# The last stage of a decoder block: adds moved to GpSimd, the scaling to ScalarE, four accumulators instead of two

## The chip, the cores and the metric

The kernel runs on one core of one Trainium2 chip. The metric is the device time of one execution in microseconds, given as the median of several runs. The median of three runs of the kernel before is 1976.53 us (1976.44 to 1977.82).

## What is computed

One decoder layer over 1024 tokens of width 1024: a mixer (gated delta rule and short convolution, merged by gates), and then a mixture of 32 experts of which each token uses two. The change touches only what stands behind the experts:

```
x   = x + gt2 * moe(h)                      # gt2: one row of 1024 numbers, per sequence
out = rmsnorm(x, normf_g)                   # x * rsqrt(mean(x*x) + eps) * normf_g
```

`moe(h)` of a token is the sum of its two experts' rows, each times that expert's weight.

## The kernel before

Programs for the five engines are written out one by one and synchronised by counting semaphores. There is no scheduler: what stands first in an engine's program is issued first, and a wait holds everything behind it on that engine.

In the last stage the 1024 tokens are eight tiles of 128 tokens (partitions) by 1024 columns, TT = 8. For each tile n:

- SyncE loads the two expert rows of each token from DRAM into `y_t` (1 MB for a tile).
- TensorE forms the weighted sum in PSUM: for each half of 512 columns two products with `turn_w`, a diagonal matrix of the weights. Four pairs of PSUM banks are in use, so a product for tile n waits for VectorE to have read tile n-4.
- VectorE multiplies the sum in PSUM by the row `gt2_row` into an accumulator `y_acc` (L2613; two halves at L2606 for tile 0), and adds `x1`, the layer's input to the experts, from SBUF (L2616; L2609 for tile 0).
- ScalarE squares `y_acc` with a sum over the row (L1726), and takes the root of the mean (L1729).
- VectorE takes the reciprocal of the root, a column of 128 numbers (L2620), and in one instruction multiplies `y_acc` by it and by the norm's row `nf_row` into `res` (L2625).
- ScalarE's queue stores `res` (L1722). The very last half tile is stored from SyncE's queue (L1266).

`y_acc` and `res` have two buffers each. VectorE's program is skewed by one tile: product and add of tile n, then reciprocal and last multiplication of tile n-1. ScalarE's is skewed likewise: square and root of tile n, then the store of tile n-1. GpSimd has nothing to do here; its program ends with the scatters of the experts' rows (L917).

Among the semaphores, `y_summed` counts TensorE's tiles, `acc_step` VectorE's products and adds, `x1_squared` and `x1_root` ScalarE's squares and roots, `x1_inv` the reciprocals, `res_done` the finished tiles and `res_out` the landed stores of the two `res` buffers.

Of the kernel before, what the change touches and what calls it, by code (L numbers as in the profile page):

```python
# [5 lines left out]
ALU = mybir.AluOpType  # L6
ACT = mybir.ActivationFunctionType
# [5 lines left out]
P = 128  # L13
HALF = 512
# [35 lines left out]
def decoder_block(nc, x, c, w_ada, b_ada, norm1_g, w_in, conv_qkv_w, a_log, dt_bias, onorm_g, w_proj_a,  # L50
                  conv_sc_w, w_proj_b, w_out, norm2_g, w_group, b_group, w_expert, b_expert, w1, w3, w2,
                  normf_g, out):
    _, T, D = x.shape
    KD = D // P
    TT = T // P
# [17 lines left out]
    LEVELS = [32, 64]  # L73
# [37 lines left out]
    def at(name, shape, dt=F32):  # L111

        n = 4
        for s in shape[1:]:
            n *= s
        t = nc.alloc_sbuf_tensor_at(name, shape, dt, offset=top[0])
        top[0] += (n + 31) // 32 * 32
        return t
# [203 lines left out]
    x1 = at("x1", [P, TT, D])  # L322
# [95 lines left out]
    gt2_row = at("gt2_row", [P, D])  # L418
    nf_row = at("nf_row", [P, D])
# [10 lines left out]
    assert top[0] <= R2  # L430
    top[0] = R2
    turn_w = at("turn_w", [P, TOP_K, TT, P])
    y_acc = at("y_acc", [P, 2, D])
    y_sq = at("y_sq", [P, D])
    res = at("res", [P, 2, D])
    stat3 = at("stat3", [P, 3, TT])
# [3 lines left out]
    with ctx:  # L440
# [3 lines left out]
        ps = ctx.enter_context(nc.psum_tensor("ps", [P, 8, HALF], F32))  # L444
# [167 lines left out]
        def tile_arrivals(n):  # L612

            return 16 * (n // 4) + (320 if n % 4 < 2 else 64)

        def past(n):
            return n + 1
# [166 lines left out]
        def _(pool):  # L784
# [147 lines left out]
            def over_pool(b, s, j):  # L932
                gather(b, s)
                scatter(b, s)
            over_blocks(pool, over_pool)

        @block.sync
        def _(sp):
# [332 lines left out]
        def _(act):  # L1271
# [444 lines left out]
            for n in range(TT):  # L1716
                for k in range(TOP_K):
                    act.activation(turn_w[:, k, n], ident[:], ACT.Copy, scale=wts[:, k, n:n + 1]).then_inc(w_turned, 1)

            def store(n, cols):  # L1720
                act.wait_ge(res_done, n + 1)
                act.dma_start(out[0, n * P:(n + 1) * P, cols], res[:, n % 2, cols]).then_inc(res_out[n % 2], 16)  # L1722

            for n in range(TT):
                act.wait_ge(acc_step, 2 * n + 4)
                act.activation(y_sq[:], y_acc[:, n % 2], ACT.Square, accum_out=stat3[:, 0, n:n + 1])\  # L1726
                   .then_inc(x1_squared, 1)
                act.wait_ge(x1_squared, TT + n + 1)
                act.activation(stat3[:, 1, n:n + 1], stat3[:, 0, n:n + 1], ACT.Sqrt, bias=eps_col[:], scale=1.0 / D)\  # L1729
                   .then_inc(x1_root, 1)  # L1730
                if n >= 1:
                    store(n - 1, slice(0, D))
            store(TT - 1, slice(0, HALF))

        @block.vector
        def _(dve):
# [855 lines left out]
            over_blocks(dve, over_dve)  # L2592

            dve.wait_ge(rows_in, 16 * 10)
            for n in range(TT + 1):
                if n < TT:
                    s = n % 2

                    if n >= 2:
                        dve.wait_ge(res_done, n - 1)  # L2600
                        dve.wait_ge(x1_squared, TT + n - 1)
                    if n == 0:
                        for half in range(2):
                            cols = slice(half * HALF, (half + 1) * HALF)
                            dve.wait_ge(y_summed, half + 1)
                            dve.tensor_tensor(y_acc[:, 0, cols], ps[:, half], gt2_row[:, cols], ALU.mult)\  # L2606
                               .then_inc(acc_step, 1)
                            dve.wait_ge(acc_step, 2 * half + 1)
                            dve.tensor_tensor(y_acc[:, 0, cols], y_acc[:, 0, cols], x1[:, 0, cols], ALU.add)\  # L2609
                               .then_inc(acc_step, 1)  # L2610
                    else:
                        dve.wait_ge(y_summed, n + 2)
                        dve.tensor_tensor(y_acc[:, s], ps[:, 2 * (n % 4):2 * (n % 4) + 2].rearrange("p b d -> p (b d)"),  # L2613
                                          gt2_row[:], ALU.mult).then_inc(acc_step, 1)
                        dve.wait_ge(acc_step, 2 * n + 3)
                        dve.tensor_tensor(y_acc[:, s], y_acc[:, s], x1[:, n], ALU.add).then_inc(acc_step, 1)  # L2616
                if n >= 1:
                    m = n - 1
                    dve.wait_ge(x1_root, TT + m + 1)
                    dve.reciprocal(stat3[:, 2, m:m + 1], stat3[:, 1, m:m + 1]).then_inc(x1_inv, 1)  # L2620
                    dve.wait_ge(x1_inv, TT + m + 1)
                    if m >= 2:
                        dve.wait_ge(res_out[m % 2], 16 * (m // 2))
                    for cols in (slice(0, D),) if m < TT - 1 else (slice(0, HALF), slice(HALF, D)):
                        dve.scalar_tensor_tensor(out=res[:, m % 2, cols], in0=y_acc[:, m % 2, cols],  # L2625
                                                 scalar=stat3[:, 2, m:m + 1], in1=nf_row[:, cols],
                                                 op0=ALU.mult, op1=ALU.mult).then_inc(res_done, 1)

        @block.tensor
        def _(pe):  # L2630
# [603 lines left out]
            for n in range(TT):  # L3234
# [1 line left out]
                if n:  # L3236
                    pe.wait_ge(tile_in[n % 4], tile_arrivals(n))
                if n >= 4:
                    pe.wait_ge(acc_step, 2 * (n - 4) + 3)
                for half in range(2):  # L3240
                    if n == 0:
                        pe.wait_ge((first_half_in, tile_in[0])[half], (16, tile_arrivals(0))[half])
# [35 lines left out]
```

## Time and profile before

| | us |
|---|---|
| median of the runs (3) | 1976.53 |
| the profiled execution, its own time | 1979.88 |
| its span, first to last instruction | 1977.9 |
| TensorE busy | 1908.4 |
| VectorE busy | 1473.9 |
| ScalarE busy | 982.2 |
| GpSimd busy | 314.5 |

The profiled execution took 3.35 us longer than the median of the runs, and its own time is 1.98 us more than its span. Over the whole span TensorE is busiest (96%), but that is an average over all stages. The last stage, from the first load of `y_t` at 1930.4 us on, makes up the last 47.5 us of the span, and it has limits of its own. Engines are named PE (TensorE), PEld (its weight load), DVE (VectorE), ACT (ScalarE), POOL (GpSimd) and SP (SyncE); ACTq and SPq are the places where those two issue DMAs.

### The profile page before, as it was taken

To read this page: it belongs to the slowest core of one execution; us is meant where nothing else is said; L and a number is where in the kernel's file an instruction comes from. 1 tells how busy PE (TensorE), PEld (TensorE's weight loads), DVE (VectorE), ACT (ScalarE), POOL (GpSimd) and SP (SyncE) were. 2 spreads that over 40 slices of the span, in tenths; PEclk is the share of its full clock that TensorE was granted. 3 is DMA by queue.
4 is the path that set the end of the run, shared out by engine and by line. 5 is a ranking of instruction groups with operands and counts; after the bars stand their busy time and mean duration, and the time that the engine had idled before them with its cause. 6 is when DMAs were issued, how large, how long until landed. Compare 5 with 4: busy or idle time off the path is not lost.

```text
span 1977.9 us, 28478 instructions
## 1 busy us (share of the span) xinstructions
PE 1908.4 (96%) x9519; PEld 1584.6 (80%) x9519; DVE 1473.9 (75%) x1966; ACT 982.2 (50%) x1354; POOL 314.5 (16%) x243
## 2 busy tenths in 40 slices
PE   5999999999999999999999899998999999999996
PEld 5778888778888888888888787876888888888883
DVE  6966676676756858658577455677999999999996
ACT  5343223301453544535535343125888788788863
POOL 0332323001102101021011000001222222222210
PEclk7999999999999999999999999998999999999998
DMA  8133223687132222222232678437999999999966
GB/s 301 32 82 103 68 80 106 213 294 248 40 106 72 70 75 77 80 70 71 84 93 59 206 266 262 140 143 280 372 383 383 382 380 381 386 387 383 400 252 257
DMA packets 225500, 398.93 MB, mean 202 GB/s; under 512 B 50805, under 2 KB 163878, under 8 KB 199974
## 3 DMA queue, kind: packets, MB, share of 16 engines
q1 hardware_dynamic: 205254, 342.28, 49.8%
q10 hardware_dynamic: 10976, 39.15, 5.1%
q0 software_dynamic: 9216, 16.80, 2.2%
q8 instruction: 32, 0.52, 0.1%
q14 instruction: 22, 0.18, 0.0%
HBM read 356.89 MB, written 58.06 MB: 210 GB/s over the span
## 4 chain that ended last, share of the span: by engine, by line
PE 70%; DVE 13%; DMA 6%; ACT 5%; issue 5%; SPq 1%; ACTq 0%; DVEq 0%; POOL 0%; POOLq 0%
PE ps L3152 17%; PE ps L2756 13%; PE ps L769 12%; PE ps L3196 9%; PE ps L3047 4%; PE ps L2786 3%; PE ps L3138 1%; DVE vv L2019 1%; DMA inv_rows<-inv_d 1%; DMA so_lo<-o_lo_d 1%; DMA inv_d<-sub_x 1%; PE ps L2950 1%; PE ps L2980 1%; PE ps L3176 1%; PE ps L2994 1%
## 5 line engine op out<-in xcount | busy, mean ns | idle before, releaser
L637 DVE TENSOR_TENSOR mw_lo<-mw_raw,mw_hi 128x2048 fp32r<-128x2048 f32 x192 | 436.9, 2290 | 44.0 <-ACT mw_hi L632 43.8
L632 ACT ACTIVATE mw_hi<-mw_raw 128x2048 fp32r<-128x2048 f32 x192 | 368.1, 1919 | 116.2 <-PE ps L3152 67.0
L769 PE MATMUL ps<-h_hi,w_lo 128*128 128x512 f32 x704 | 287.9, 409 | 3.0 <-ACT mod_rows L1447 1.3
L769 PE MATMUL ps<-h_hi,w_hi 128*128 128x512 f32 x704 | 275.5, 391 | 0.0
L769 PE MATMUL ps<-h_lo,w_hi 128*128 128x512 f32 x704 | 274.9, 391 | 0.0
L3152 PE MATMUL ps<-mw_hi,xT_lo 128*128 128x512 f32 x512 | 203.9, 398 | 3.1 <-DVE xT_lo L2525 2.3
L3152 PE MATMUL ps<-mw_hi,xT_hi 128*128 128x512 f32 x512 | 201.1, 393 | 0.0
L3152 PE MATMUL ps<-mw_lo,xT_hi 128*128 128x512 f32 x512 | 200.3, 391 | 0.0
L769 PEld LDWEIGHTS ps<-h_hi,w_hi 128*128 128x128 f32 x704 | 132.6, 188 | 28.4
L769 PEld LDWEIGHTS ps<-h_hi,w_lo 128*128 128x128 f32 x704 | 133.0, 189 | 26.6 <-ACT conv_in L1454 1.8
L769 PEld LDWEIGHTS ps<-h_lo,w_hi 128*128 128x128 f32 x704 | 133.2, 189 | 22.3
L909 POOL DMA_INDIRECT xg<-h_d,tok_now x32 | 80.8, 2524 | 292.8 <-DVE tok_now L2515 276.3
L3152 PEld LDWEIGHTS ps<-mw_hi,xT_lo 128*128 128x128 f32 x512 | 96.8, 189 | 23.3 <-DVE xT_lo L2525 2.9
L3152 PEld LDWEIGHTS ps<-mw_hi,xT_hi 128*128 128x128 f32 x512 | 96.7, 189 | 21.0
L3152 PEld LDWEIGHTS ps<-mw_lo,xT_hi 128*128 128x128 f32 x512 | 96.9, 189 | 19.3
L698 ACT ACTIVATE w_hi<-w_raw 128x1024 fp32r<-128x1024 f32 x60 | 62.1, 1050 | 93.3 <-DMA w_raw<-in_w_proj_b_dram 59.6
L874 POOL TENSOR_TENSOR X<-inv_rows,sub_mask 128x128 f32<-128x128 f32 x64 | 49.2, 804 | 335.2 <-DMA inv_rows<-inv_d 335.2
L1856 DVE TENSOR_TENSOR comb<-ps,comb 128x512 f32<-128x512 f32 x98 | 66.4, 689 | 47.0 <-PE ps L2756 43.9
L3196 PE MATMUL ps<-mw_hi,hidT_lo 128*128 128x512 f32 x248 | 99.2, 400 | 0.0
L703 DVE TENSOR_TENSOR w_lo<-w_raw,w_hi 128x1024 fp32r<-128x1024 f32 x60 | 74.1, 1236 | 30.3 <-ACT w_hi L698 29.0
L3196 PE MATMUL ps<-mw_lo,hidT_hi 128*128 128x512 f32 x248 | 96.7, 390 | 0.0
L3196 PE MATMUL ps<-mw_hi,hidT_hi 128*128 128x512 f32 x248 | 96.6, 390 | 0.0
(436 smaller groups left out, 4042.4 us busy)
## 6 DMA issues: line engine op xcount, KB each, us to landing
mw_raw<-in_w_dram SPq DMA_DIRECT2D x192, 1024.0 KB, 8.2
w_raw<-in_w_in_dram SPq DMA_DIRECT2D x44, 512.0 KB, 5.0
ada_h<-in_w_ada_dram SPq DMA_DIRECT2D x32, 512.0 KB, 6.0
pair_w<-in_w_in_dram SPq DMA_DIRECT2D x28, 512.0 KB, 4.8
y_t<-y_d SPq DMA_DIRECT2D x7, 1024.0 KB, 10.1
ada_sc<-in_w_ada_dram SPq DMA_DIRECT2D x4, 1024.0 KB, 8.7
s_d<-sc_acc ACTq DMA_DIRECT2D x8, 512.0 KB, 5.5
gate_b_d<-gate_sig ACTq DMA_DIRECT2D x8, 512.0 KB, 5.0
```

The costliest lines, as they stand in the source:

```text
L632: act.activation(mw_hi[off % NSPLIT][:], mw_raw[off % NRAW][:], ACT.Copy).then_inc(mw_hi_done, 1)
L637: dve.tensor_tensor(mw_lo[off % NSPLIT][:], mw_raw[off % NRAW][:], mw_hi[off % NSPLIT][:], ALU.subtract).then_inc(mw_lo_done, 1)
L698: act.activation(w_hi[:, t["slot"]], w_raw[:, t["slot"]], ACT.Copy).then_inc(w_hi_done, 1)
L703: dve.tensor_tensor(w_lo[:, t["slot"]], w_raw[:, t["slot"]], w_hi[:, t["slot"]], ALU.subtract).then_inc(w_lo_done, 1)
L769: last = pe.matmul(dst, lhs[:, s, k], rhs[:, k, cols], start=(k == 0 and part == 0), stop=(k == KD - 1 and part == 2))
L909: pool.indirect_dma_start(xg[:, s], None, h2_d, bass.IndirectOffsetOnAxis(tok_now[:, s:s + 1], axis=0), bounds_check=T - 1, oob_is_err=Fal ...
L1856: dve.tensor_tensor(out[:], ps[:, bank], other[:], ALU.add).then_inc(combined, 1)
L2756: last = pe.matmul(ps[:, bank], (op_lo, op_hi, op_hi)[part][o][:, k], moving((0, 1, 0)[part], k), start=(k == 0 and part == 0), stop=(k == ...
L2786: last = pe.matmul(ps[:, 2 + 2 * p + half], (w_lo, w_hi, w_hi)[part][:, s, k], (s_hi, s_lo, s_hi)[part][k][:, cols], start=(k == 0 and par ...
L3047: last = pe.matmul(ps[:, 2 * s + half], lhs, rhs[:, k, half * HALF:(half + 1) * HALF], start=(k == 0 and part == 0), stop=(k == KD - 1 and ...
L3152: last = pe.matmul(dst, lhs[:, k0 + k], rhs[:, cols], start=(first and k == 0 and part == 0), stop=(final and k == 3 and part == 2))
L3196: last = pe.matmul(ps[:, bank + half], lhs[:, 2 * part + f], rhs[:, cols], start=(part == 0 and f == 0 and n == 0), stop=(part == 1 and f ...
```

## The change

GpSimd adds `x1` for tiles 1 to 5 (`BY_POOL`). VectorE still adds for tiles 0, 6 and 7. ScalarE gets a new instruction for each tile, `scale_y`, which multiplies the accumulator in place by the reciprocal column. VectorE's last instruction then multiplies only by `nf_row` (`finish`). There are four accumulators. VectorE's program is skewed further: product of tile n (`weigh`), reciprocal of tile n-1 (`invert`), last multiplication of tile n-3 (`finish`). ScalarE's program for tile n is: square and root of n, scaling of n-1, store of n-2. The number of `res` buffers stays two, and TensorE's and SyncE's programs differ only in the numbers that they wait for.

```diff
--- before.py
+++ after.py
@@ -430,7 +430,8 @@
     assert top[0] <= R2
     top[0] = R2
     turn_w = at("turn_w", [P, TOP_K, TT, P])
-    y_acc = at("y_acc", [P, 2, D])
+    y_acc = at("y_acc", [P, 4, D])
+    BY_POOL = range(1, 6)
     y_sq = at("y_sq", [P, D])
     res = at("res", [P, 2, D])
     stat3 = at("stat3", [P, 3, TT])
@@ -613,6 +614,10 @@
 
             return 16 * (n // 4) + (320 if n % 4 < 2 else 64)
 
+        def weighed(n):
+
+            return 4 + n + max(0, n - len(BY_POOL) - 1)
+
         def past(n):
             return n + 1
 
@@ -933,6 +938,10 @@
                 gather(b, s)
                 scatter(b, s)
             over_blocks(pool, over_pool)
+
+            for n in BY_POOL:
+                pool.wait_ge(acc_step, weighed(n))
+                pool.tensor_tensor(y_acc[:, n % 4], y_acc[:, n % 4], x1[:, n], ALU.add).then_inc(pool_step, 1)
 
         @block.sync
         def _(sp):
@@ -1717,19 +1726,30 @@
                 for k in range(TOP_K):
                     act.activation(turn_w[:, k, n], ident[:], ACT.Copy, scale=wts[:, k, n:n + 1]).then_inc(w_turned, 1)
 
+            def scale_y(n):
+                act.wait_ge(x1_inv, TT + n + 1)
+                act.activation(y_acc[:, n % 4], y_acc[:, n % 4], ACT.Copy, scale=stat3[:, 2, n:n + 1]).then_inc(x1_root, 1)
+
             def store(n, cols):
                 act.wait_ge(res_done, n + 1)
                 act.dma_start(out[0, n * P:(n + 1) * P, cols], res[:, n % 2, cols]).then_inc(res_out[n % 2], 16)
 
             for n in range(TT):
-                act.wait_ge(acc_step, 2 * n + 4)
-                act.activation(y_sq[:], y_acc[:, n % 2], ACT.Square, accum_out=stat3[:, 0, n:n + 1])\
+                if n in BY_POOL:
+                    act.wait_ge(pool_step, 9 + len(LEVELS) + n)
+                else:
+                    act.wait_ge(acc_step, weighed(n) + (1 if n else 0))
+                act.activation(y_sq[:], y_acc[:, n % 4], ACT.Square, accum_out=stat3[:, 0, n:n + 1])\
                    .then_inc(x1_squared, 1)
                 act.wait_ge(x1_squared, TT + n + 1)
                 act.activation(stat3[:, 1, n:n + 1], stat3[:, 0, n:n + 1], ACT.Sqrt, bias=eps_col[:], scale=1.0 / D)\
                    .then_inc(x1_root, 1)
                 if n >= 1:
-                    store(n - 1, slice(0, D))
+                    scale_y(n - 1)
+                if n >= 2:
+                    store(n - 2, slice(0, D))
+            scale_y(TT - 1)
+            store(TT - 2, slice(0, D))
             store(TT - 1, slice(0, HALF))
 
         @block.vector
@@ -2592,39 +2612,55 @@
             over_blocks(dve, over_dve)
 
             dve.wait_ge(rows_in, 16 * 10)
-            for n in range(TT + 1):
-                if n < TT:
-                    s = n % 2
-
-                    if n >= 2:
-                        dve.wait_ge(res_done, n - 1)
-                        dve.wait_ge(x1_squared, TT + n - 1)
-                    if n == 0:
-                        for half in range(2):
-                            cols = slice(half * HALF, (half + 1) * HALF)
-                            dve.wait_ge(y_summed, half + 1)
-                            dve.tensor_tensor(y_acc[:, 0, cols], ps[:, half], gt2_row[:, cols], ALU.mult)\
-                               .then_inc(acc_step, 1)
-                            dve.wait_ge(acc_step, 2 * half + 1)
-                            dve.tensor_tensor(y_acc[:, 0, cols], y_acc[:, 0, cols], x1[:, 0, cols], ALU.add)\
-                               .then_inc(acc_step, 1)
-                    else:
-                        dve.wait_ge(y_summed, n + 2)
-                        dve.tensor_tensor(y_acc[:, s], ps[:, 2 * (n % 4):2 * (n % 4) + 2].rearrange("p b d -> p (b d)"),
-                                          gt2_row[:], ALU.mult).then_inc(acc_step, 1)
-                        dve.wait_ge(acc_step, 2 * n + 3)
-                        dve.tensor_tensor(y_acc[:, s], y_acc[:, s], x1[:, n], ALU.add).then_inc(acc_step, 1)
-                if n >= 1:
-                    m = n - 1
-                    dve.wait_ge(x1_root, TT + m + 1)
-                    dve.reciprocal(stat3[:, 2, m:m + 1], stat3[:, 1, m:m + 1]).then_inc(x1_inv, 1)
-                    dve.wait_ge(x1_inv, TT + m + 1)
-                    if m >= 2:
-                        dve.wait_ge(res_out[m % 2], 16 * (m // 2))
-                    for cols in (slice(0, D),) if m < TT - 1 else (slice(0, HALF), slice(HALF, D)):
-                        dve.scalar_tensor_tensor(out=res[:, m % 2, cols], in0=y_acc[:, m % 2, cols],
-                                                 scalar=stat3[:, 2, m:m + 1], in1=nf_row[:, cols],
-                                                 op0=ALU.mult, op1=ALU.mult).then_inc(res_done, 1)
+
+            def weigh(n):
+
+                s = n % 4
+                if n >= 4:
+                    dve.wait_ge(res_done, n - 3)
+                    dve.wait_ge(x1_squared, TT + n - 3)
+                if n == 0:
+                    for half in range(2):
+                        cols = slice(half * HALF, (half + 1) * HALF)
+                        dve.wait_ge(y_summed, half + 1)
+                        dve.tensor_tensor(y_acc[:, 0, cols], ps[:, half], gt2_row[:, cols], ALU.mult)\
+                           .then_inc(acc_step, 1)
+                        dve.wait_ge(acc_step, 2 * half + 1)
+                        dve.tensor_tensor(y_acc[:, 0, cols], y_acc[:, 0, cols], x1[:, 0, cols], ALU.add)\
+                           .then_inc(acc_step, 1)
+                    return
+                dve.wait_ge(y_summed, n + 2)
+                dve.tensor_tensor(y_acc[:, s], ps[:, 2 * (n % 4):2 * (n % 4) + 2].rearrange("p b d -> p (b d)"),
+                                  gt2_row[:], ALU.mult).then_inc(acc_step, 1)
+                if n not in BY_POOL:
+                    dve.wait_ge(acc_step, weighed(n))
+                    dve.tensor_tensor(y_acc[:, s], y_acc[:, s], x1[:, n], ALU.add).then_inc(acc_step, 1)
+
+            def invert(m):
+
+                dve.wait_ge(x1_root, TT + m + 1 + max(0, m - 1))
+                dve.reciprocal(stat3[:, 2, m:m + 1], stat3[:, 1, m:m + 1]).then_inc(x1_inv, 1)
+
+            def finish(m):
+                if m >= 2:
+                    dve.wait_ge(res_out[m % 2], 16 * (m // 2))
+                dve.wait_ge(x1_root, TT + 2 * m + (3 if m < TT - 1 else 2))
+                for cols in (slice(0, D),) if m < TT - 1 else (slice(0, HALF), slice(HALF, D)):
+                    dve.tensor_tensor(res[:, m % 2, cols], y_acc[:, m % 4, cols], nf_row[:, cols], ALU.mult)\
+                       .then_inc(res_done, 1)
+
+            for n in range(2):
+                weigh(n)
+            invert(0)
+            weigh(2)
+            invert(1)
+            for n in range(3, TT):
+                weigh(n)
+                invert(n - 1)
+                finish(n - 3)
+            invert(TT - 1)
+            for m in range(TT - 3, TT):
+                finish(m)
 
         @block.tensor
         def _(pe):
@@ -3236,7 +3272,7 @@
                 if n:
                     pe.wait_ge(tile_in[n % 4], tile_arrivals(n))
                 if n >= 4:
-                    pe.wait_ge(acc_step, 2 * (n - 4) + 3)
+                    pe.wait_ge(acc_step, weighed(n - 4))
                 for half in range(2):
                     if n == 0:
                         pe.wait_ge((first_half_in, tile_in[0])[half], (16, tile_arrivals(0))[half])
```

VectorE's program at tiles 3 and 4, before; `y_acc<-ps,gt_row` is the product, `y_acc<-y_acc,x_228` the add, `RECIPROCAL` the reciprocal and `res<-` the last multiplication:

```order
L2613 TENSOR_TENSOR y_acc<-ps,gt_row 128x1024 [waits y_summed,x1_squared,res_done]
L2616 TENSOR_TENSOR y_acc<-y_acc,x_228 128x1024 [waits acc_step]
L2620 RECIPROCAL stat_312<-stat_312 128x1 [waits x1_root]
L2625 SCALAR_TENSOR_TENSOR res<-y_acc,stat_312,nf_row 128x1024 [waits res_out0,x1_inv]
L2613 TENSOR_TENSOR y_acc<-ps,gt_row 128x1024 [waits y_summed,x1_squared,res_done]
```

The same place now: the product and reciprocal of tile 3, then those of tile 4.

```order
L2633 TENSOR_TENSOR y_acc<-ps,gt_row 128x1024 [waits y_summed]
L2642 RECIPROCAL stat_312<-stat_312 128x1 [waits x1_root]
L2649 TENSOR_TENSOR res<-y_acc,nf_row 128x1024 [waits x1_root]
L2633 TENSOR_TENSOR y_acc<-ps,gt_row 128x1024 [waits y_summed,x1_squared,res_done]
L2642 RECIPROCAL stat_312<-stat_312 128x1 [waits x1_root]
L2649 TENSOR_TENSOR res<-y_acc,nf_row 128x1024 [waits x1_root]
```

The add is gone from VectorE here, and the last multiplication behind the product of tile 3 is that of tile 0 (before, the one behind the product and add of tile 3 was that of tile 2). It has two tensors in SBUF as inputs and waits for a ScalarE step.

ScalarE's program for the last two tiles, before; `y_sq` is the square, the next row the root, `DMA out_dram<-res` a store:

```order
L1726 ACTIVATE y_sq,stat_312<-y_acc 128x1024 [waits acc_step]
L1729 ACTIVATE stat_312<-stat_312,eps_col 128x1 [waits x1_squared]
L1722 DMA out_dram<-res 128x1024 [waits res_done]
L1726 ACTIVATE y_sq,stat_312<-y_acc 128x1024 [waits acc_step]
L1729 ACTIVATE stat_312<-stat_312,eps_col 128x1 [waits x1_squared]
L1722 DMA out_dram<-res 128x1024 [waits res_done]
L1722 DMA out_dram<-res 128x512 [waits res_done]
```

The same tiles now; `y_acc<-y_acc,stat_312` is the new scaling:

```order
L1742 ACTIVATE y_sq,stat_312<-y_acc 128x1024 [waits acc_step]
L1745 ACTIVATE stat_312<-stat_312,eps_col 128x1 [waits x1_squared]
L1731 ACTIVATE y_acc<-y_acc,stat_312 128x1024 [waits x1_inv]
L1735 DMA out_dram<-res 128x1024 [waits res_done]
L1742 ACTIVATE y_sq,stat_312<-y_acc 128x1024 [waits acc_step]
L1745 ACTIVATE stat_312<-stat_312,eps_col 128x1 [waits x1_squared]
L1731 ACTIVATE y_acc<-y_acc,stat_312 128x1024 [waits x1_inv]
L1735 DMA out_dram<-res 128x1024 [waits res_done]
L1731 ACTIVATE y_acc<-y_acc,stat_312 128x1024 [waits x1_inv]
L1735 DMA out_dram<-res 128x1024 [waits res_done]
L1735 DMA out_dram<-res 128x512 [waits res_done]
```

Between the root of tile 6 and the square of tile 7 there now stand a scaling and the store of tile 4, where the store of tile 5 stood. Behind the root of tile 7 two scalings and the store of tile 5 come ahead of the store of tile 6.

## Rows read from the trace of the kernel before

**Rows 1.** The last stage as one stretch: busy time of each engine (and instructions), clock, DMA.

```profile
core 0: us, PE busy (x) PEld busy (x) DVE busy (x) ACT busy (x) POOL busy (x), PEclk, DMA share, GB/s
1944.00:1975.20 31.20, 20.56 (x48) 8.74 (x46) 28.23 (x31) 10.44 (x23) 0.00 (x0) 0.90 0.60 245
```

**Rows 2.** Timeline, VectorE: start, duration (us), instruction, and idle time before it.

```profile
1944.00 1.23 DVE L2613 TENSOR_TENSOR y_acc<-ps,gt_row 128x1024 f32<-128x1024 f32 x1 [2.44 <-PE ps L3245]
...
1956.43 1.28 DVE L2625 SCALAR_TENSOR_TENSOR res<-y_acc,stat,nf_row 128x1024 f32<-128x1024 f32 x1 [2.05 <-DMA out_dram<-res]
...
1965.58 1.23 DVE L2613 TENSOR_TENSOR y_acc<-ps,gt_row 128x1024 f32<-128x1024 f32 x1
1966.84 1.22 DVE L2616 TENSOR_TENSOR y_acc<-y_acc,x 128x1024 f32<-128x1024 f32 x1
1967.98 0.15 DVE L2620 RECIPROCAL stat<-stat 128x1 f32<-128x1 f32 x1
1968.17 1.28 DVE L2625 SCALAR_TENSOR_TENSOR res<-y_acc,stat,nf_row 128x1024 f32<-128x1024 f32 x1
1969.49 1.23 DVE L2613 TENSOR_TENSOR y_acc<-ps,gt_row 128x1024 f32<-128x1024 f32 x1
...
1973.72 1.42 DVE L2625 SCALAR_TENSOR_TENSOR res<-y_acc,stat,nf_row 128x512 f32<-128x512 f32 x2
1975.16 0.34 SPq L1266 DMA_DIRECT2D out_dram<-res  x1
```

**Rows 3.** Timeline, square and root of tile 7 on ScalarE, then VectorE's reciprocal.

```profile
1972.01 1.06 ACT L1726 ACTIVATE y_sq<-y_acc 128x1024 f32<-128x1024 f32 x1 [2.44 <-DVE y_acc L2616]
...
1973.19 0.29 ACT L1729 ACTIVATE stat<-stat,eps_col 128x1 f32<-128x1 f32 x1
...
1973.52 0.17 DVE L2620 RECIPROCAL stat<-stat 128x1 f32<-128x1 f32 x1
```

**Rows 4.** Timeline, TensorE: the products of tiles 1 to 7, merged.

```profile
1940.29 24.27 PE L3245 MATMUL ps<-y_t,turn_w 128*128 128x512 f32 x56 [0.19 <-DMA y_t<-y_d]
```

**Rows 5.** Three lines of GpSimd: ns min/median/max, first and last start.

```profile
L825 POOL TENSOR_TENSOR center<-center,incl x1: 452/452/452, 5.6 to 5.6; 128x128 f32<-128x128 f32 x1
L845 POOL TENSOR_TENSOR w_sums<-pair_w,pair_w x14: 1286/1296/1753, 81.1 to 336.0; 128x512 f32<-128x512 f32 x14
L867 POOL TENSOR_TENSOR decay<-decay,neg_mask x8: 2380/2384/2665, 485.3 to 1035.2; 128x1024 f32<-128x1024 f32 x8
```

**Rows 6.** Timeline: VectorE and GpSimd, both with two inputs in SBUF; the third alone.

```profile
62.88 1.33 POOL L834 TENSOR_TENSOR sums_raw<-h_sum 128x512 f32<-128x512 f32 x1
62.99 1.77 DVE L1823 TENSOR_TENSOR sums_raw<-sums_raw,h_sum 128x512 f32<-128x512 f32 x1
...
74.81 0.68 DVE L1823 TENSOR_TENSOR sums_raw<-sums_raw,h_sum 128x512 f32<-128x512 f32 x1
...
125.50 1.74 POOL L848 TENSOR_TENSOR pair_w<-pair_w 128x512 f32<-128x512 f32 x1
126.01 1.78 DVE L1885 TENSOR_TENSOR prod<-comb,comb 128x512 f32<-128x512 f32 x1
```

**Rows 7.** Timeline: VectorE with one input in PSUM beside a GpSimd instruction.

```profile
174.70 2.01 DVE L1856 TENSOR_TENSOR comb<-ps,comb 128x512 f32<-128x512 f32 x3
174.84 1.29 POOL L851 TENSOR_TENSOR w_sums<-pair_w,w_sums 128x512 f32<-128x512 f32 x1 [8.22 <-DVE op_lo L728]
```

**Rows 8.** ScalarE's copies of a tile of 1024 columns: count, busy us, mean ns, idle.

```profile
L1606 ACT ACTIVATE wo_hi<-w_raw 128x1024 f32 x4 | 4.2, 1043 | 0.0
```

**Rows 9.** Timeline: ScalarE issues a store and goes on.

```profile
108.02 0.36 ACTq L1344 DMA_DIRECT2D gate_b_d<-gate_sig  x1
108.43 0.60 ACT L1331 ACTIVATE comb<-ps 128x512 f32<-128x512 f32 x1 [0.44 <-ACT gate_sig L1340]
```

**Rows 10.** DMA issues from 1944 us to the end: KB each, median us to landing.

```profile
out_dram<-res ACTq DMA_DIRECT2D x7, 512.0 KB, 2.6
out_dram<-res SPq DMA_DIRECT2D x1, 256.0 KB, 2.2
```

## The prediction

> **What bounds the kernel now.** I read the page's slices first, then the last stage by itself, since the diff touches nothing else. From 1944.00 us to the last issue of a store VectorE is busy for 28.23 of 31.20 us, TensorE for 20.56 and ScalarE for 10.44; GpSimd does nothing [rows 1]. Then I read the timeline of VectorE: its instructions follow each other at once. One tile takes product 1.23, add 1.22, reciprocal 0.15 and last multiplication 1.28, and the next tile's product starts 3.91 us after the last one (1965.58 to 1969.49) [rows 2]. Its one stall on the way is 2.05 us for a `res` buffer whose store hadn't landed [rows 2]. ScalarE's square and root lie beside the next tile's work, but for tile 7 they stand in the open: 1.51 us from the square's start to the reciprocal (1972.01 to 1973.52) [rows 3]. TensorE works through tiles 1 to 7 without a stop and ends at 1940.29 + 24.27 = 1964.56 [rows 4]; with tile 1 handed over at 1944.00 that is 20.56 / 6 = 3.43 us per tile. So VectorE bounds the stage at 3.91 where TensorE could go 3.43. Tile 7's product starts at 1969.49, 4.9 us behind TensorE: six tiles at 0.48 and the stall. That is all there is to win by a faster VectorE.
>
> The number to keep is the tail: from the start of tile 7's product to the issue of the last store, 1969.49 to 1975.16, are 5.67 us [rows 2]. What the change does to the start of that product and to the length of this tail is the whole sum; what follows the issue stays as it is.
>
> **What is removed.** Five adds leave VectorE, 5 x 1.24 = 6.2 us of its time, and the last multiplication with two factors instead of three is an ordinary product, 1.23 instead of 1.28 [rows 2].
>
> **What GpSimd's add costs.** The trace has none of just this kind. Nearest are 2.38 us for 1024 columns where one input repeats a short row, and 1.29 for 512 columns with two full inputs, twice which is 2.58; 0.45 for 128 columns says that a part of each is fixed [rows 5]. A line through 0.45 and 1.29 gives 2.41 at 1024. I take 2.40, and 0.05 for the start behind the product; the bounds are 2.38 and 3.48, the latter twice the 1.74 of an add that met VectorE [rows 6]. The Trainium skill (GPSIMD Engine Reference, section Elementwise — side-by-side cycle accounting) gives 4497 ns for an fp32 add of 2048; half of it, 2.25 as an estimate, would make the sum below 0.5 us smaller.
>
> **What that add does to VectorE.** `finish` reads `y_acc` and `nf_row`, both in SBUF. In the trace a VectorE instruction of that sort beside a GpSimd add doesn't run slower, it waits: GpSimd's ends at 62.88 + 1.33 = 64.21, VectorE's (0.68 alone) at 62.99 + 1.77 = 64.76, that is 0.55 later; the other pair gives 127.79 - 127.24 = 0.55 as well [rows 6]. So 0.13 of the 0.68 lies beside the wait, and at 1024 columns 1.23 - 0.13 = 1.10 is left after GpSimd's end. A product with an input in PSUM isn't held: three in 2.01 us, 0.67 each, with GpSimd's instruction at its usual 1.29 beside them [rows 7]. So `weigh` is free, and `finish` is not.
>
> The Trainium skill (SBUF — State Buffer, section SBUF: two separate sides) states this as an exclusive lock on a shared pair of ports, held for the whole instruction, which VectorE needs for two SBUF inputs. By it the reciprocal, with one input, goes through, and the sum stays as below; no run here shows a reciprocal beside a GpSimd add. If it were held too, `finish` would start 0.19 later in each of three tiles, 0.6 us more in all.
>
> **The path now.** The product of tile 3 cannot start before TensorE's 1944.00 + 2 x 3.43 = 1950.86, and ends at 1952.09. GpSimd's add of tile 3 starts at once and holds until 1954.54. Reciprocal 2 is ready earlier (product of tile 2 ends 1948.66, add 2.45, square and root 1.51: 1952.62), so `finish(0)` is asked for at 1952.81, waits, and ends at 1954.54 + 1.10 = 1955.64. Only then comes the product of tile 4, and it starts the next GpSimd add ahead of `finish(1)`. The period is 1.23 + 2.45 + 1.10 + 0.03 = 4.81 us, longer than the 3.91 before: `finish(1)` ends at 1960.45, `finish(2)` at 1965.26. ScalarE keeps up: store, square and root of tile 3 lead from 1955.64 to a reciprocal at 1957.6, while GpSimd holds until 1959.35.
>
> Tiles 6 and 7 are added on VectorE: product, add, reciprocal and `finish` take 1.26 + 1.14 + 0.19 + 1.23 = 3.82 by the starts in [rows 2]. So `finish(3)` ends at 1965.29 + 3.82 = 1969.11, and the product of tile 7 starts at 1969.13, 0.36 us ahead of before. All that the five adds freed is spent in waits but for this.
>
> **The tail now.** Two new waits stand behind that product. ScalarE must issue `store(4)` before the square of tile 7, and that waits for `finish(4)`, which VectorE does behind the add of tile 7 and reciprocal 6: 1969.13 + 3.82 = 1972.95. The issue holds ScalarE 0.41 (108.02 to 108.43) [rows 9], so the square starts at 1973.37, and reciprocal 7 at 1974.88. Only behind it stands `finish(5)`, to 1976.30. Its store goes out and takes 2.6 us to land [rows 10]; tile 7 wants that same `res` buffer, so `finish(7)` starts at 1978.92, and its two halves lead to the last issue 1.44 later (1973.72 to 1975.16 before [rows 2]): 1980.36. The tail is 11.23 us instead of 5.67.
>
> **What costs nothing.** A scaling is a ScalarE instruction over 1024 columns, 1.04 us by the nearest copy [rows 8]. With square and root (1.4) and a store's 0.41 ScalarE has 2.9 us of work in 4.81. Scaling 6 lies beside reciprocal 7 and `finish(5)`; scaling 7, 1976.7 to 1977.8, lies beside the landing of `store(5)`. If that landed at once, scaling 7 would be what `finish(7)` waits for and the tail would be 1.1 us shorter. Four accumulators keep the product of tile n from waiting for `finish(n-2)`; VectorE's own order makes them worth nothing here.
>
> **Sum.** -0.36 + (11.23 - 5.67) = +5.2 us. Against the profiled execution's own 1979.88 that is 1985.1; against the median of the runs, 3.35 lower, 1976.53 + 5.2 = 1981.7. With GpSimd's add at 2.38 and the landing at the 2.2 of the smaller store [rows 10] it is +4.7, with reciprocals held and adds of 2.58 +6.3.
>
> **Rivals.**
> - *The two engines overlap after all.* `finish` takes 1.23 wherever it stands, TensorE sets the pace up to tile 6, product 7 starts at 1964.99, and the new tail gives 1976.22: +1.1 us, 1977.6, no change. For it: the pairs in [rows 6] are other tiles at other places of SBUF. Against it: two pairs agree to 0.01 us.
> - *GpSimd's adds are slower.* At 3.48 each of the three periods is 1.1 longer: 1985.0. For it: that length occurs beside VectorE [rows 6]; against it: the product, which alone runs at the add's start, doesn't disturb it [rows 7].
> - *TensorE becomes the bound and the tail stays as it was.* Product 7 at 1964.58, tail 5.67: the last issue at 1970.25, -4.9 us, 1971.6. It needs a free overlap and, on ScalarE, a store that waits without holding the square behind it, and a `res` buffer free in time. It decides from the point at which product 7 starts before 1975.16 - 11.23 = 1963.93; TensorE isn't done with tile 7 before 1964.56, so with the new tail no order of the rest can gain.
>
> **How the numbers follow.** Chances: forecast 0.72, overlap 0.17, slow adds 0.08, TensorE's pace with the old tail 0.03. A measurement of this kernel can tell about 0.2% from no change, 3.95 us. The forecast's own range is 1980.2 to 1983.2, and about 0.09 of its 0.72 lies below 1980.5. So slower: 0.63 + 0.08 = 0.71; same: 0.17 + 0.09 = 0.26; faster: 0.03. The range reaches down to the overlap, 1977.4, and up to 1984.5, a little short of the slow adds.
>
> **What would show it.** In the changed profile: `finish(0)` to `finish(2)` at about 2.8 us each (1.1 after the end of a GpSimd add) and the later ones at 1.23; products of tiles 4 to 6 some 4.8 us apart; GpSimd's adds near 2.4; the square of tile 7 released by a store's issue and not by the add; before the last two halves VectorE idle some 1.3 us for a landing of `out`. Wrong would be: `finish` at 1.23 beside a GpSimd add, TensorE named as the releaser of products 4 to 7, or the square of tile 7 starting right behind the add of tile 7.

## The result, and the profile after

The changed kernel is slower: 1983.18 us against 1977.17 (medians of 8 runs each), ratio 1.0028 with a 95% interval of 1.0018 to 1.0037, that is 3.6 to 7.3 us of 1977, about a quarter of a percent. 1981.7 was predicted.

In the profiled executions the last stage is best compared by itself, from the start of tile 1's product to the issue of the last store. Nothing ahead of it differs in what it computes (but for one copy of a row in three of the experiments), yet its start lies anywhere from 1938.95 to 1946.20 us in the twelve profiles of this study. What follows the last issue takes 4.3 to 5.2 us in all of them, so beside the stage itself it is this start by which the whole times of the profiled executions differ. Before, the stage is 1944.00 to 1975.16 [rows 2], 31.16 us. After, it is 1940.85 to 1976.68, 35.83 us: 4.67 more.

Here is VectorE's timeline of the changed kernel (start and duration in us, idle time in brackets), the rows that answer to [rows 2]:

```profile
1940.85 1.22 DVE L2633 TENSOR_TENSOR y_acc<-ps,gt_row 128x1024 f32<-128x1024 f32 x1 [2.48 <-PE ps L3281]
...
1947.71 1.22 DVE L2633 TENSOR_TENSOR y_acc<-ps,gt_row 128x1024 f32<-128x1024 f32 x1 [1.50 <-PE ps L3281]
1949.48 0.16 DVE L2642 RECIPROCAL stat<-stat 128x1 f32<-128x1 f32 x1 [0.54 <-ACT stat L1745]
1949.56 2.90 DVE L2649 TENSOR_TENSOR res<-y_acc,nf_row 128x1024 f32<-128x1024 f32 x1
1952.49 1.22 DVE L2633 TENSOR_TENSOR y_acc<-ps,gt_row 128x1024 f32<-128x1024 f32 x1
...
1954.48 2.75 DVE L2649 TENSOR_TENSOR res<-y_acc,nf_row 128x1024 f32<-128x1024 f32 x1
1957.26 1.22 DVE L2633 TENSOR_TENSOR y_acc<-ps,gt_row 128x1024 f32<-128x1024 f32 x1
...
1959.24 2.76 DVE L2649 TENSOR_TENSOR res<-y_acc,nf_row 128x1024 f32<-128x1024 f32 x1
1962.03 1.23 DVE L2633 TENSOR_TENSOR y_acc<-ps,gt_row 128x1024 f32<-128x1024 f32 x1
...
1964.51 1.20 DVE L2649 TENSOR_TENSOR res<-y_acc,nf_row 128x1024 f32<-128x1024 f32 x1
1965.74 1.22 DVE L2633 TENSOR_TENSOR y_acc<-ps,gt_row 128x1024 f32<-128x1024 f32 x1
```

and GpSimd's add of tile 3 beside the first of these last multiplications (L2649, `finish`):

```profile
1949.02 2.35 POOL L944 TENSOR_TENSOR y_acc<-y_acc,x 128x1024 f32<-128x1024 f32 x1 [1.08 <-DVE y_acc L2633]
```

The add ends at 1951.37. `finish` of tile 0, which starts at 1949.56 by the profile, ends at 1952.46, 1.09 later. The wait isn't shown as idle time: the profile books it as part of a busy instruction, of 2.90 us instead of 1.20. So VectorE, with five adds fewer, is still booked as busy for 26.02 us of the stage, 28.23 before [rows 1]. The products up to tile 3 come at TensorE's 3.43 us, those of tiles 4 to 6 at 4.78, 4.77 and 4.77, and that of tile 7 starts 24.89 us behind tile 1's, 25.49 before [rows 2].

The end of the changed kernel, all engines (SPq and ACTq rows are issues of stores):

```profile
1967.00 1.23 DVE L2637 TENSOR_TENSOR y_acc<-y_acc,x 128x1024 f32<-128x1024 f32 x1
...
1968.22 1.21 DVE L2649 TENSOR_TENSOR res<-y_acc,nf_row 128x1024 f32<-128x1024 f32 x1
1969.46 0.34 ACTq L1735 DMA_DIRECT2D out_dram<-res  x1
1969.84 1.06 ACT L1742 ACTIVATE y_sq<-y_acc 128x1024 f32<-128x1024 f32 x1 [1.20 <-DVE res L2649]
...
1971.35 0.16 DVE L2642 RECIPROCAL stat<-stat 128x1 f32<-128x1 f32 x1 [1.93 <-ACT stat L1745]
1971.43 2.36 DVE L2649 TENSOR_TENSOR res<-y_acc,nf_row 128x1024 f32<-128x1024 f32 x2
...
1975.36 1.29 DVE L2649 TENSOR_TENSOR res<-y_acc,nf_row 128x512 f32<-128x512 f32 x2 [1.56 <-DMA out_dram<-res]
1976.68 0.34 SPq L1275 DMA_DIRECT2D out_dram<-res  x1
```

The add of tile 7 ends at 1968.23, but its square starts at 1969.84: ScalarE stood at the store of tile 4, which waited for `finish(4)` (1968.22, the last multiplication behind that add). VectorE then waits 1.93 us for the root and, behind `finish(5)` and `finish(6)`, 1.56 us for a landing. From tile 7's product to the last issue are 10.94 us, 5.67 before [rows 2]. So -0.60 + 5.27 = +4.67.

### The profile page after: what moved, and what is told of

Same layout as the page of the kernel before. It is cut to its first block, busy times and chain, and to the rows that moved or that the text cites. A ratio compares the mean times of both kernels' runs of the same rounds, so it can differ in the third digit from the quotient of the medians.

```text
span 1979.3 us, 28484 instructions
## 1 busy us (share of the span) xinstructions
PE 1909.7 (96%) x9519; PEld 1586.8 (80%) x9519; DVE 1471.5 (74%) x1961; ACT 990.7 (50%) x1362; POOL 326.5 (16%) x248
## 4 chain that ended last, share of the span: by engine, by line
PE 68%; DVE 14%; DMA 6%; ACT 5%; issue 4%; SPq 1%; ACTq 0%; POOL 0%; DVEq 0%; POOLq 0%
PE ps L3188 17%; PE ps L2792 13%; PE ps L774 11%; PE ps L3232 9%; PE ps L3083 4%; PE ps L2822 3%; PE ps L3174 1%; DVE qk L2039 1%; DVE vv L2039 1%; DMA inv_rows<-inv_d 1%; PE ps L3105 1%; DMA inv_d<-sub_x 1%; PE ps L2986 1%; PE ps L3016 1%; PE ps L3212 1%
```

## The experiments

The theory has two parts that add: GpSimd's add shuts out a VectorE instruction with two inputs in SBUF, which takes away what five adds less could give; and the new order lengthens the way from tile 7's product to the last store by waits on ScalarE's store and on a `res` buffer. Three times are given of each kernel, from one profiled execution: "stage", from the start of tile 1's product to the issue of the last store; "product 7", from there to the start of tile 7's product; and "tail", from the start of tile 7's product to that issue. Before they are 31.16, 25.49 and 5.67 us, in the changed kernel 35.83, 24.89 and 10.94. Device times are given as ratios to the kernel before with their 95% intervals. In the edits `...` stands for lines left out.

### GpSimd's adds taken back

```diff
-    BY_POOL = range(1, 6)
+    BY_POOL = range(0)
...
-            return 4 + n + max(0, n - len(BY_POOL) - 1)
+            return 4 + n + max(0, n - 1) if n else 4
```

> The changed kernel with BY_POOL empty: VectorE adds all eight tiles, everything else (order, scaling on ScalarE, four accumulators) as changed. Measure: the stage from the start of tile 1's product to the issue of the last store, 31.16 us before and 35.83 us changed. Theory (GpSimd's adds hold finish): finish falls from 2.75-2.90 to 1.2 us everywhere, a tile takes product 1.26, add 1.14, reciprocal 0.08 and finish 1.23 = 3.71 us, product 7 starts some 21.7 us after product 1 (24.89 changed), the tail of 10.94 us stays: 32.6 us, 3.2 less than changed, still 1.5 more than before; device time about 1978.5. Rival (the new order alone costs the 5 us, GpSimd's adds only replace VectorE's): 5 more adds on VectorE make it longer, 36 us or more.

Measured: stage 32.64 us, product 7 at 21.72, tail 10.92; ratio 1.0018 (1.0008 to 1.0027). VectorE with all eight adds, timeline at tile 5:

```profile
1953.24 1.22 DVE L2633 TENSOR_TENSOR y_acc<-ps,gt_row 128x1024 f32<-128x1024 f32 x1
...
1954.50 1.22 DVE L2637 TENSOR_TENSOR y_acc<-y_acc,x 128x1024 f32<-128x1024 f32 x1
...
1955.72 1.20 DVE L2649 TENSOR_TENSOR res<-y_acc,nf_row 128x1024 f32<-128x1024 f32 x1
...
1956.96 1.22 DVE L2633 TENSOR_TENSOR y_acc<-ps,gt_row 128x1024 f32<-128x1024 f32 x1
```

A tile takes 3.72 us here and 4.77 with GpSimd's help. Helping costs 3.2 us of the stage; the order alone (with its scaling and its accumulators), without any GpSimd, costs the other 1.5. That is a net figure: its tail is 5.25 us longer than before, but tile 7's product comes 3.77 earlier, of which the stall of 2.05 in [rows 2] is a part.

### The norm's row in PSUM

```diff
...
+            dve.tensor_copy(ps[:, 6:8].rearrange("p b d -> p (b d)"), nf_row[:]).then_inc(masks_done, 1)
...
-                    dve.tensor_tensor(res[:, m % 2, cols], y_acc[:, m % 4, cols], nf_row[:, cols], ALU.mult)\
+                    dve.tensor_tensor(res[:, m % 2, cols], y_acc[:, m % 4, cols], ps[:, 6:8].rearrange("p b d -> p (b d)")[:, cols], ALU.mult)\
...
-                        last = pe.matmul(ps[:, 2 * (n % 4) + half], turn_w[:, k, n], y_t[:, n, k, cols],
+                        last = pe.matmul(ps[:, 2 * (n % 3) + half], turn_w[:, k, n], y_t[:, n, k, cols],
```

> The changed kernel, but the norm's row is copied into two banks of PSUM ahead of the stage and finish reads it there; TensorE uses three pairs of banks instead of four. So finish has one input in SBUF and GpSimd still adds five tiles. Theory (the two engines exclude each other only where VectorE reads two tensors in SBUF): finish takes 1.2 to 1.3 us beside a GpSimd add, products come at TensorE's 3.43 us, product 7 starts about 21.0 us after product 1, with the tail of 10.94 the stage is 31.9 us, 3.9 less than changed and 0.8 more than before; device time about 1977.5. Rival (any two instructions of these engines exclude each other, or the order is the cost): finish stays at 2.7 us and the stage at 35.8.

Measured: stage 31.89 us, product 7 at 20.98, tail 10.91; ratio 1.0009 (0.9998 to 1.0021). The last multiplication beside the same add:

```profile
1950.26 2.36 POOL L944 TENSOR_TENSOR y_acc<-y_acc,x 128x1024 f32<-128x1024 f32 x1 [1.07 <-DVE y_acc L2636]
...
1950.82 1.20 DVE L2652 TENSOR_TENSOR res<-y_acc,ps 128x1024 f32<-128x1024 f32 x1
```

It starts 0.56 into GpSimd's add and takes 1.20. Same add, same order, same adds left to VectorE: only the place of one row has changed (a copy ahead of the stage puts it there, and TensorE has three pairs of banks instead of four, which is no help), and 3.94 us are back. This is the prediction's rival in which the engines overlap, priced at +1.1 against before; it shows +0.73.

### Four res buffers

```diff
-    res = at("res", [P, 2, D])
+    res = at("res", [P, 4, D])
...
-        res_out = [sem(f"res_out{n}") for n in range(2)]
+        res_out = [sem(f"res_out{n}") for n in range(2)] + [first_half_in, params_in]
...
```

The waits and stores that use these buffers go by `% 4` instead of `% 2`.

> The changed kernel with four res buffers instead of two, so that finish(7) need not wait for the store of tile 5. Theory: the 1.56 us of idle before the last finish shrink to the wait for scaling 7, which ends 1.1 us earlier than that landing: stage 34.7 us (35.83 changed); finish beside GpSimd stays at 2.75. Rival (the landing is hidden by something else that ends at the same time, or the tail is bound by ScalarE's scaling anyway): 35.8.

Measured: stage 34.79 us, product 7 at 24.89, tail 9.90; ratio 1.0030 (1.0019 to 1.0042). What the last `finish` waits for has changed as forecast, from a landing to scaling 7:

```profile
1976.37 1.29 DVE L2650 TENSOR_TENSOR res<-y_acc,nf_row 128x512 f32<-128x512 f32 x2 [0.53 <-ACT y_acc L1732]
```

1.04 us of the tail are the buffer's. In whole runs that is too little to see.

### Stores from SyncE's queue

```diff
+            for n in range(TT - 1):
+                sp.wait_ge(res_done, n + 1)
+                sp.dma_start(out[0, n * P:(n + 1) * P, :], res[:, n % 2]).then_inc(res_out[n % 2], 16)
...
-                if n >= 2:
-                    store(n - 2, slice(0, D))
             scale_y(TT - 1)
-            store(TT - 2, slice(0, D))
```

> The changed kernel with the stores of tiles 0 to 6 issued from SyncE's queue, so that ScalarE neither waits for finish(4) nor spends 0.4 us ahead of the square of tile 7. Theory: square 7 starts right behind add 7, 1.6 us earlier against the product, and the last issue comes about 1.7 us earlier: stage 34.1 us (35.83 changed); products 4 to 6 still 4.77 us apart. Rival (the square of tile 7 is not on the path, since finish(5) to finish(7) on VectorE and the landing of store 5 set the end): 35.8.

Measured: stage 32.74 us, tail 9.32, product 7 at 23.42; ratio 1.0014 (1.0003 to 1.0025). The tail is 1.62 shorter, as expected, but the stage is 1.36 shorter than the 34.1 expected: the products were not 4.77 apart. Those of tiles 3 to 6 have gaps of 4.77, 2.45 and 5.62. The cause stands in the timeline of VectorE and GpSimd (the GpSimd row merges the adds of tiles 4 and 5):

```profile
1954.02 1.22 DVE L2633 TENSOR_TENSOR y_acc<-ps,gt_row 128x1024 f32<-128x1024 f32 x1
1955.16 0.15 DVE L2642 RECIPROCAL stat<-stat 128x1 f32<-128x1 f32 x1
1955.23 1.20 DVE L2649 TENSOR_TENSOR res<-y_acc,nf_row 128x1024 f32<-128x1024 f32 x1
1955.33 5.65 POOL L944 TENSOR_TENSOR y_acc<-y_acc,x 128x1024 f32<-128x1024 f32 x2 [2.42 <-DVE y_acc L2633]
1956.47 1.23 DVE L2633 TENSOR_TENSOR y_acc<-ps,gt_row 128x1024 f32<-128x1024 f32 x1
...
1960.27 1.78 DVE L2649 TENSOR_TENSOR res<-y_acc,nf_row 128x1024 f32<-128x1024 f32 x1
1962.09 1.22 DVE L2633 TENSOR_TENSOR y_acc<-ps,gt_row 128x1024 f32<-128x1024 f32 x1
```

With ScalarE free of the store, reciprocal 3 was ready when the product of tile 4 ended, so `finish(1)` came 0.10 us ahead of GpSimd's add, and this time the add was held: the longest of the five is 3.33 us, the others 2.35. `finish(2)` then stood against the rest of the second add and took 1.78. In each of these pairs whoever comes first goes first. I had not seen that the store on ScalarE decides who that is.

### The order of before, with the adds on GpSimd

Two kernels: in both, GpSimd adds tiles 1 to 6, with four accumulators and four `res` buffers; reciprocal and last multiplication are as in the kernel before, and ScalarE doesn't scale. In the second the row stays in SBUF and TensorE keeps its four pairs of banks.

```diff
+    BY_POOL = range(1, 7)
...
+            for n in BY_POOL:
+                pool.wait_ge(acc_step, weighed(n))
+                pool.tensor_tensor(y_acc[:, n % 4], y_acc[:, n % 4], x1[:, n], ALU.add).then_inc(pool_step, 1)
...
-                                                 scalar=stat3[:, 2, m:m + 1], in1=nf_row[:, cols],
+                                                 scalar=stat3[:, 2, m:m + 1], in1=ps[:, 6:8].rearrange("p b d -> p (b d)")[:, cols],
```

> The order of the kernel before (reciprocal and last multiplication of tile n-1 in one instruction on VectorE, no scaling on ScalarE), but GpSimd adds tiles 1 to 6, the norm's row lies in PSUM, and there are four accumulators and four res buffers. Theory (exclusion only with two SBUF inputs, tail set by the order): products at TensorE's 3.43 us, product 7 at 20.6 us after product 1, the old tail of 5.67: stage 26.3 us, 4.9 less than before and 9.5 less than changed; device time about 1972. Rival (GpSimd's adds hold VectorE also with a row in PSUM): the last multiplication waits 2.3 us for each add, period about 4.9: stage 35 us.

> As e5 (order of before, GpSimd adds tiles 1 to 6, four accumulators and four res buffers), but the norm's row stays in SBUF. So only the adds are moved. Theory: each last multiplication is asked for just after a GpSimd add has begun and is held to its end: 1.23 + 2.42 + 1.1 = 4.8 us per tile from tile 1 to tile 7, 28.7 us, and the old tail of 5.67: stage 34.4 us, 8 more than e5 and 3.2 more than before. Rival (e5 gained by the buffers or by three bank pairs, not by where the row lies): 26.4.

Measured with the row in PSUM: stage 26.35 us, product 7 at 20.69, tail 5.66; 1974.58 us, ratio 0.9975 (0.9967 to 0.9984). With the row in SBUF: stage 33.50, product 7 at 27.85, tail 5.65; ratio 1.0013 (1.0001 to 1.0025). GpSimd's add of tile 2 and VectorE's last multiplication of tile 1, first with the row in PSUM, then in SBUF:

```profile
1948.83 2.35 POOL L945 TENSOR_TENSOR y_acc<-y_acc,x 128x1024 f32<-128x1024 f32 x1 [1.07 <-DVE y_acc L2629]
...
1949.50 1.28 DVE L2642 SCALAR_TENSOR_TENSOR res<-y_acc,stat,ps 128x1024 f32<-128x1024 f32 x1
```

```profile
1952.15 2.34 POOL L945 TENSOR_TENSOR y_acc<-y_acc,x 128x1024 f32<-128x1024 f32 x1 [2.30 <-DVE y_acc L2626]
1952.17 3.40 DVE L2639 SCALAR_TENSOR_TENSOR res<-y_acc,stat,nf_row 128x1024 f32<-128x1024 f32 x1
```

7.15 us between them. Beside the kernel before with four `res` buffers (29.13 us, the next experiment) moving the adds to GpSimd makes the stage 4.37 us longer with the row in SBUF and 2.78 shorter with the row in PSUM. The period in SBUF is 4.64, a little under the 4.8 expected: after a hold the next product starts 0.07 before the recorded end of the held instruction. The kernel with the row in PSUM is the fastest of the study; TensorE sets its pace, 3.43 to 3.53 us a tile, and the tail is that of before. By its interval it beats the kernel before by 3.2 to 6.5 us; of the 4.81 us that its stage is shorter, the buffers alone give 2.03.

### Four res buffers in the kernel before

The edit is that of the `res` buffers above, made to the kernel before.

> The kernel before with four res buffers, nothing else. Theory: only the 2.05 us that the last multiplication of tile 2 waited for a landing go: stage 29.1 us (31.16 before), device time about 1974.5. Rival (the wait comes back later, for a PSUM bank or another landing): 31.2.

Measured: stage 29.13 us, all products 3.90 to 3.92 apart, tail 5.67; ratio 0.9993 (0.9984 to 1.0001). The 2.05 us stall of [rows 2] is gone and doesn't come back, but no whole-run comparison can tell it from nothing.

### GpSimd at work for nobody

```diff
+    spare = at("spare", [P, 2, D])
...
+            for n in range(1, 6):
+                pool.wait_ge(acc_step, 2 * n + 3)
+                pool.wait_ge(pool_step, 8 + len(LEVELS) + n)
+                pool.tensor_tensor(spare[:, 0], x1[:, n], x1[:, n - 1], ALU.add).then_inc(pool_step, 1)
```

and in the second kernel `pool.memset(spare[:], 0.0)` in the last line.

> The kernel before, and GpSimd adds two tiles of x1 into a spare buffer that nobody reads, five times, each started by the product of tiles 1 to 5. Nothing waits for it. Theory (exclusion by GpSimd's reads from SBUF): in each of the five tiles one of VectorE's two SBUF-SBUF instructions (add or last multiplication) is held for some 2.2 us, the product and reciprocal never: stage 31.16 + 5 x 2.2 = 42 us. Rival (what cost time was only that someone waits for GpSimd's result): 31.2.

> The same with five memsets of 2048 columns (1.8 us each) instead of the adds: GpSimd writes SBUF and reads nothing. If only a GpSimd instruction that reads SBUF excludes VectorE's: stage 31.2 us, VectorE's durations as before (1.22, 1.28). If any GpSimd instruction does: one of VectorE's SBUF-SBUF instructions held by up to 1.7 us in each of five tiles, up to 39.5 us.

Measured with adds (one execution): stage 38.65 us. VectorE and GpSimd at tile 2:

```profile
1950.25 1.22 DVE L2622 TENSOR_TENSOR y_acc<-y_acc,x 128x1024 f32<-128x1024 f32 x1
1950.29 3.40 POOL L941 TENSOR_TENSOR spare<-x 128x1024 f32<-128x1024 f32 x1 [2.42 <-DVE y_acc L2619]
1951.39 0.15 DVE L2626 RECIPROCAL stat<-stat 128x1 f32<-128x1 f32 x1
...
1951.58 3.19 DVE L2631 SCALAR_TENSOR_TENSOR res<-y_acc,stat,nf_row 128x1024 f32<-128x1024 f32 x1
```

VectorE's add came first by 0.04 us and holds GpSimd's, which takes 3.40 instead of the 2.35 of the changed kernel's adds; the reciprocal goes through; the last multiplication is held to 3.19. Five tiles at 5.82 instead of 3.91 are 9.55 us, less the 2.05 us stall, which is now hidden: 7.5, as measured. I had expected 2.2 for each and forgotten the stall. Nobody waits for these sums, so the cost is the hold and no wait for a result.

With memsets (one execution): stage 31.63 us, every VectorE instruction as long as before:

```profile
1950.24 1.22 DVE L2622 TENSOR_TENSOR y_acc<-y_acc,x 128x1024 f32<-128x1024 f32 x1
1950.26 1.80 POOL L941 MEMSET spare<- 128x2048 f32 x1 [2.11 <-DVE y_acc L2619]
...
1951.57 1.28 DVE L2631 SCALAR_TENSOR_TENSOR res<-y_acc,stat,nf_row 128x1024 f32<-128x1024 f32 x1
```

The 0.47 more is the wait for the first store's landing, 2.53 us here and 2.05 before. These GpSimd instructions, which only write SBUF, hold nothing.

### The changed kernel with all three remedies

Norm's row in PSUM, four `res` buffers, and the stores from SyncE, as in the edits above.

> The changed kernel with the three remedies at once: norm's row in PSUM, four res buffers, stores of tiles 0 to 6 from SyncE. Theory: product 7 some 20.9 us after product 1 as with the row alone; in the tail square 7 starts behind add 7, then reciprocal 7 at 4.0 us, finish(5), finish(6) and finish(7) follow at once: last issue 7.9 us behind product 7. Stage 28.8 us, 7 less than changed, 2.4 less than before, 2.4 more than e5, whose tail has no scaling and no finish of tile 5 in it. Rival (something else keeps the tail of the changed order near 9 to 11 us): 30 us or more.

Measured: stage 28.66 us, product 7 at 20.98, tail 7.68; ratio 0.9991 (0.9981 to 1.0001).

```profile
1942.92 1.23 DVE L2637 TENSOR_TENSOR y_acc<-ps,gt_row 128x1024 f32<-128x1024 f32 x1 [2.85 <-PE ps L3285]
...
1963.90 1.22 DVE L2637 TENSOR_TENSOR y_acc<-ps,gt_row 128x1024 f32<-128x1024 f32 x1
...
1968.01 3.54 DVE L2653 TENSOR_TENSOR res<-y_acc,ps 128x1024 f32<-128x1024 f32 x4
...
1971.58 0.33 SPq L1279 DMA_DIRECT2D out_dram<-res  x1
```

The remedies give 7.2 us, more than the changed kernel lost: 3.9 are the hold and 3.3 the tail. But what follows the last issue, 4.3 to 4.7 us in the eleven other profiles, is 5.2 here, so the execution gains 0.5 to 0.9 less than its stage. From tile 1's product to its end it takes 33.9 us, and the kernel before with four `res` buffers 33.8: mended, the changed kernel gains no more than those buffers alone, and the old order with the adds on GpSimd and the row in PSUM is 3.0 us shorter than it (30.9).

## Why the prediction was right

The forecast was right in sign, size and mechanism; its sum was +5.2 us, the stage shows +4.67. By its own steps:

- *GpSimd's add at 2.40.* Measured 2.35, each of the five, the first one behind the scatters too.
- *`finish` ends 1.10 behind the add, 2.8 us in all.* Measured 1.09 behind it; 2.90, 2.75 and 2.76. The hold, read from two pairs of 512 columns [rows 6], carries over to 1024 columns. The first experiment removes the adds and the second the second SBUF input; each brings `finish` back to 1.20.
- *A product from PSUM isn't held.* Right, but the changed kernel hardly tests it: its products stand beside at most the last 0.23 us of an add (1944.28 and 1947.71), and take 1.22. The kernel with SyncE's stores does: the product of tile 5 at 1956.47 lies inside GpSimd's adds and takes 1.23.
- *The reciprocal goes through.* It could not be read before. After, it takes 0.16 at 1949.48, inside the add that runs from 1949.02. The bound of +0.6 us was not needed. This agrees with the Trainium skill (SBUF — State Buffer, section SBUF: two separate sides), by which VectorE needs the shared pair of ports for two SBUF inputs; with the memsets it agrees as well that only a GpSimd instruction that reads SBUF stands against it.
- *Period 4.81, product 7 only 0.36 earlier.* Measured 4.77, and 0.60 earlier. About half of the 0.24 between them is the step from the reciprocal to `finish` behind the add of tile 6 (1964.43 to 1964.51): 0.08 and not the 0.19 of [rows 2], since `finish` no longer waits for that reciprocal. The rest is mostly the three periods, each 0.03 to 0.04 shorter with the add at 2.35.
- *Tail 11.23.* Measured 10.94. The same 0.11 counts twice in it, the landing took 2.67 and not 2.6, and the last two halves took 1.32, not 1.44, as products with two factors. Stores on SyncE give 1.62 of it back, buffers 1.04.
- *Scaling on ScalarE hidden.* It took 1.13 and not 1.04 us, and was hidden, but for the last one once the buffers were doubled (0.53).
- *The rival with TensorE's pace and the old tail, -4.9.* Not this kernel, but the one with the order of before and the row in PSUM does just that: -4.81 us. What the rival lacked was a free overlap and the old order, and the experiments gave it both; 2.03 us of it the buffers give without any help from GpSimd.
- *Four accumulators worth nothing.* They cost and save nothing in the sum, but the new order can't do without them: `finish(n-3)` stands behind the product of tile n, so four tiles are in work at once. The 6.2 us for five adds, which isn't a term of the sum either, takes 1.24 for each; the rows show 1.22.

What the prediction missed is small: that a store's place in ScalarE's program also decides which of the two engines comes first. The stage's +4.67 lies inside the interval of the device times (+3.6 to +7.3). What their medians show beyond it (+6.0) is within the scatter of the stage's start and stays unexplained, and it brought the measured 1983.18 close to the forecast's upper end. Without GpSimd and with four `res` buffers, too, the ratios give about 2 us more than the stages (+3.6 against +1.48, +5.9 against +3.63), at the edge of their intervals; a small cost of the new code ahead of the stage isn't shown, and isn't ruled out.

## What to carry to other kernels

Before work is moved from VectorE to GpSimd, list which VectorE instructions will run beside it and have two tensor inputs in SBUF: here each of them that came while a GpSimd add from SBUF was running waited for its end, and the profile showed the wait as busy time. If one of the two inputs can be put in PSUM, here a constant row at the price of a pair of banks, both can run at full speed: 1.20 us beside 2.36. When a pipeline is made deeper, work out the way from the last tile's first instruction to the last store by itself; a wait in an engine's program ahead of the last tile can stand in the open there (1.62 us for the store of tile 4).

## What was not expected of the hardware

A VectorE multiplication with its second input in PSUM takes no longer than from SBUF: 1.20 against 1.20 us with two factors, 1.28 against 1.28 with three. And the first to come goes first even by a few hundredths of a us between the recorded starts, in either direction: VectorE's add, 0.04 ahead, held GpSimd's for 1.05 us in the kernel with the idle adds; GpSimd's, 0.02 ahead, held VectorE's last multiplication for 2.12 us (3.40 instead of 1.28) in the old order with the row in SBUF.
